# Local attention in a two-block transformer kernel: scores over 64 rows against scores over 128 rows with zeros

**Profiler page.** The page is one execution under the profiler, slowest core; times in us unless marked ns, Lnnn a source line. Parts: engine busy times, 40 slices in busy tenths (PEclk is TensorE's granted clock), DMA queues, the critical chain, the costliest instruction groups (busy, mean ns, idle before and its releaser), DMA issues.

```text
span 4349.2 us, 52574 instructions
## 1 busy us (share of the span) xinstructions
PE 3903.0 (90%) x22131; PEld 3264.4 (75%) x22131; DVE 1646.4 (38%) x2827; ACT 1406.1 (32%) x2205; POOL 1157.0 (27%) x717
## 2 busy tenths in 40 slices
PE   6989877999997888888799989999978878998999
PEld 4867656888876677776688878888867765687888
DVE  3344562112126655656422231111348844222123
ACT  4223333212125322232332342221345534343223
POOL 2011012121122314233423341121323422243323
PEclk8989998999998898989799979999989987898999
DMA  4221123333341020110333332222232210143333
GB/s 143 78 70 35 49 88 111 102 102 97 102 125 55 20 58 28 50 39 30 97 112 106 104 105 64 63 64 63 83 96 59 63 41 10 54 123 105 97 97 107
DMA packets 471925, 336.69 MB, mean 77 GB/s; under 512 B 17529, under 2 KB 445579, under 8 KB 471691
## 3 DMA queue, kind: packets, MB, share of 16 engines
q1 hardware_dynamic: 471691, 333.34, 25.9%
HBM read 331.20 MB, written 2.10 MB: 77 GB/s over the span
## 4 chain that ended last, share of the span: by engine, by line
PE 75%; DVE 11%; ACT 4%; DMA 4%; POOL 3%; issue 3%; SPq 0%; POOLq 0%; DVEq 0%; ACTq 0%
PE PS L107 73%; DVE A L124 2%; DVE A L132 2%; PE PS L115 2%; POOL RWr L124 1%; POOL TM L124 1%; DMA RW<-in_mod_w 1%; ACT RWH L121 1%; DMA RW<-in_ffn_w_in 1%; DVE TM L132 1%; POOL A L124 1%; DVE SM L144 1%; DVE TM L124 1%; ACT A L118 0%; DVE HT L129 0%
## 5 line engine op out<-in xcount | busy, mean ns | idle before, releaser
L124 POOL TENSOR_TENSOR RWr<-RW,RWH 128x1024 fp32r<-128x1024 f32 (+3 forms) x320 | 733.1, 2293 | 2451.9 <-ACT RWH L121 2440.1
L107 PE MATMUL PS<-HTH,RWH 128*128 128x512 f32 (+3 forms) x3376 | 1220.9, 362 | 68.6 <-POOL RWr L124 27.0
L107 PE MATMUL PS<-HTr,RWH 128*128 128x512 f32 (+3 forms) x3376 | 1195.1, 354 | 0.0
L107 PE MATMUL PS<-HTH,RWr 128*128 128x512 f32 (+3 forms) x3376 | 1193.1, 353 | 0.0
L107 PE MATMUL PS<-Ar,RWH 128*128 128x512 f32 (+1 forms) x3264 | 841.0, 349 | 33.8 <-POOL RWr L124 16.4
L107 PEld LDWEIGHTS PS<-HTH,RWH 128*128 128x128 f32 (+2 forms) x3376 | 652.1, 193 | 188.3 <-issue 74.8
L107 PEld LDWEIGHTS PS<-HTH,RWr 128*128 128x128 f32 (+2 forms) x3376 | 650.6, 193 | 88.5 <-issue 2.8
L107 PEld LDWEIGHTS PS<-HTr,RWH 128*128 128x128 f32 (+2 forms) x3376 | 652.3, 193 | 84.3 <-issue 3.1
L121 ACT ACTIVATE RWH<-RW 128x1024 fp32r<-128x1024 f32 (+2 forms) x475 | 477.0, 1007 | 668.5 <-DMA RW<-in_ffn_w_out 257.8
L107 PEld LDWEIGHTS PS<-Ar,RWH 128*128 128x128 f32 x3264 | 581.1, 197 | 128.1 <-issue 24.2
L107 PE MATMUL PS<-Ar,RWr 128*128 128x512 f32 (+1 forms) x1632 | 562.8, 345 | 0.0
(11 more groups left out here) (178 smaller groups left out, 3802.2 us busy)
## 6 DMA issues: line engine op xcount, KB each, us to landing
RW<-in_ffn_w_in SPq DMA_DIRECT2D x176, 512.0 KB, 3.9
RW<-in_mod_w SPq DMA_DIRECT2D x96, 512.0 KB, 4.2
RW<-in_w_ada SPq DMA_DIRECT2D x72, 512.0 KB, 3.6
RW<-in_ffn_w_out SPq DMA_DIRECT2D x64, 512.0 KB, 3.7
RW<-in_ffn_w_out SPq DMA_DIRECT2D x64, 384.0 KB, 3.2
RW<-in_mix_w_in SPq DMA_DIRECT2D x41, 512.0 KB, 3.8
RW<-in_ssd_w_in SPq DMA_DIRECT2D x40, 512.0 KB, 3.9
RW<-in_ev_w_in SPq DMA_DIRECT2D x24, 512.0 KB, 4.6
```

The source lines that it names most:

```text
L107: return self._ins(self.real and self.real.matmul(o, l, r, start=start, stop=stop, skip_group_check=True))
L124: return self._ins(self.real and self.real.tensor_tensor(out=o, in0=i0, in1=i1, op=op))
```

**Starting point.**

| quantity | value |
|---|---|
| time before, median of 3 runs | 4341.41 us (4334.81 to 4348.99) |
| profiled execution: time, span | 4351.0 us, 4349.2 us |
| TensorE (PE) busy, share of the span | 3903.0 us, 90% |
| VectorE (DVE) busy | 1646.4 us, 38% |
| ScalarE (ACT) busy | 1406.1 us, 32% |
| GpSimd (POOL) busy | 1157.0 us, 27% |
| mean granted TensorE clock | 0.925 |
| first scores of the window stage | from 3579.32 us |

**Reference program.**

```python
def window_attention(q, k, v, kc, vc, sink):
    ...
    kb, vb = band(k), band(v)
    ...
    s_band = jnp.einsum('bkgnqd,bknsd->bkgnqs', qb, kb).astype(jnp.float32) * scale
    s_band = jnp.where(valid, s_band, NEG_INF)
    s_ctx = jnp.einsum('bkgnqd,bksd->bkgnqs', qb, kc).astype(jnp.float32) * scale
    sink_b = sink.astype(jnp.float32).reshape(KVH, G)[None, :, :, None, None, None]
    p = softmax_with_sink(jnp.concatenate([s_band, s_ctx], axis=-1), sink_b).astype(v.dtype)
    o = (jnp.einsum('bkgnqs,bknsd->bkgnqd', p[..., :3 * BLOCK], vb)
         + jnp.einsum('bkgnqs,bksd->bkgnqd', p[..., 3 * BLOCK:], vc))
    ...
```

**Change tried.** The keys are kept in two tiles instead of one. The first has the keys in rows 0 to 63 and zeros in rows 64 to 127, the second has zeros above and the keys below. A score product now reads all 128 rows: the queries of both heads against the tile that holds zeros on the rows of the other head. VectorE fills the zeros at the start of the stage, and the copies of the keys out of the product's bank and the last rotary addition are each split into two operations over 64 rows. The number and the columns of the score products stay.

```diff
@@ -2887,9 +2887,11 @@
         self.wt = [x.rearrange("p (x j n) -> p x j n", x=5, j=4) for x in (TM[:, 0:2560], early)]
         self.WM = al(256).rearrange("p (d n) -> p d n", d=2)
         self.q = al(2048).rearrange("p (m t) -> p m t", t=512)
-        self.kk = al(1536).rearrange("p (m t) -> p m t", t=768)
+
+        self.kk = al(3072).rearrange("p (b m t) -> p b m t", b=2, t=768)
         self.vv = al(1536).rearrange("p (c v d n) -> p c v d n", c=6, v=2, d=2)
         self.es = (al(640), TM[:, 2560:3200], TM[:, 3200:3840], TM[:, 3840:4480])
+        assert at[0] <= 18432
         self.SK = k.sink
         self.st = tuple(k.dst[:, 8 * i:8 * i + 8] for i in range(3))
         self.units = [(n, 4 * kv + j) for kv in range(2) for n in range(4) for j in range(4)]
@@ -2969,14 +2971,14 @@
             p.mm(pv[:, 0:512], k.perm, self.raw, True, True).then_inc("pe.win", "rope", i)
         elif step == "score":
             n, h = self.units[a[0]]
-            r, kv = slice(64 * (h % 2), 64 * (h % 2) + 64), h // 4
-            lq = self.q[r, h // 2, n * 128:n * 128 + 128]
+            kk, lq = self.kk[:, h % 2, h // 4, :], self.q[:, h // 2, n * 128:n * 128 + 128]
             pv = k.banks.take(p, 2, "win", "score", *a)
+            p.wait_ge("v.win_zero", 0)
             p.wait_ge("v.win_rope", max(h // 2, 1))
             for x, c in self.keys(n)[:-2]:
                 at = 128 * x if x < 2 else 512
-                p.mm(pv[:, at:at + 128], lq, self.kk[r, kv, c * 128:c * 128 + 128], True, True)
-            p.mm(pv[:, 640:896], lq, self.kk[r, kv, 512:768], True, True).then_inc("pe.win", "score", *a)
+                p.mm(pv[:, at:at + 128], lq, kk[:, c * 128:c * 128 + 128], True, True)
+            p.mm(pv[:, 640:896], lq, kk[:, 512:768], True, True).then_inc("pe.win", "score", *a)
         elif step == "wt":
             n, _ = self.units[a[0]]
             pv = k.banks.take(p, 2, "win", "wt", *a)
@@ -3017,7 +3019,9 @@
                 s.wait_ge("v.win_rope", {5: 4, 0: 5}.get(i, i - 1))
             s.wait_ge("pe.lin", "win", "lin", i)
             if i > 3:
-                s.copy(self.kk[:, i - 4, 512:768], pv[:, 512:768])
+                for b in range(2):
+                    r = slice(64 * b, 64 * b + 64)
+                    s.copy(self.kk[r, b, i - 4, 512:768], pv[r, 512:768])
             s.act(self.raw, pv[:, 0:512], ACT.Copy, scale=0.125 if i < 4 else 1.0).then_inc("s.win_in", "raw", i).frees(
                 "win", "lin", i)
         elif step == "exp":
@@ -3062,9 +3066,12 @@
 
     def vector(self, v, step, *a):
         k = self.k
-        if step == "rope":
+        if step == "init":
+            v.wait_ge_all("win.start")
+            v.ms(self.kk[64:128, 0, :, :], 0.0)
+            v.ms(self.kk[0:64, 1, :, :], 0.0).then_inc("v.win_zero", 0)
+        elif step == "rope":
             i, = a
-            dst = self.q[:, i, :] if i < 4 else self.kk[:, i - 4, 0:512]
             v.wait_ge_all("win.start")
             v.wait_ge("in.win", 0)
             if i != 4:
@@ -3073,7 +3080,13 @@
             v.tt(self.rt, k.banks.of("win", "rope", i)[:, 0:512], self.SI, ALU.mult).then_inc("v.step").frees("win", "rope", i)
             v.tt(self.raw, self.raw, self.CO, ALU.mult).then_inc("v.step")
             v.wait_ge("v.step")
-            v.tt(dst, self.raw, self.rt, ALU.add).then_inc("v.win_rope", i)
+            if i < 4:
+                v.tt(self.q[:, i, :], self.raw, self.rt, ALU.add).then_inc("v.win_rope", i)
+            else:
+                for b in range(2):
+                    r = slice(64 * b, 64 * b + 64)
+                    made = v.tt(self.kk[r, b, i - 4, 0:512], self.raw[r, :], self.rt[r, :], ALU.add)
+                made.then_inc("v.win_rope", i)
         elif step == "score":
             t, = a
             n, h = self.units[t]
```

**Forecast.** TensorE was taken to set the pace in attention, often at half clock. Savings of 24 and 8 us, about a third kept back, left 22 us, against perhaps 2 us of side work: 4321 us, range 4298 to 4346 us.

**Effect.** The kernel needs nearly the same time, 0.48% less.

The kernel after takes 4322.43 us (median of 8 runs, 4315.40 to 4337.12) against 4345.25 us before (median of 8 runs); the ratio is 0.9952, with an interval of 0.9936 to 0.9968. It is faster by 0.5%, or 22.8 us, and the interval of the ratio spans 14 to 28 us. The time lies within the range and 1.4 us from the forecast. One slow execution, of 5561.09 us at a mean granted clock of 0.642, belongs to the run with one narrow product in each unit further down, and no ratio counts it.

A forecast was written before the change was run, and what follows sets the result against it.

The forecast's parts named there:

- That the clock goes up when the products fill all rows: Attention scores: filling 128 rows, 64 with zeros, can lift TensorE's clock; low to high saves 1.36 us per unit, 43.5 at most.
- That a score costs the same at a given clock: Score products on TensorE: with count and columns unchanged, 128 rows cost the same as before; only the clock can change.
- the sum: Attention stage: 24 us and 8 us saved, a third kept back leaving 22 us, less 2 us side work; 4321 us forecast.
- the clock's term: Attention on TensorE: 24 us from a low-clock share of 0.55, plus 8 us for value products; 22 us left after other engines.
- 24 us for scores and transposes: Attention's 32 units: saving if the low-clock share of 0.55, from a mean clock of 0.72 over 3600 to 3700 us, goes.
- 8 us for value products: Attention's value products: they begin less often at the low clock, saving an estimated 8 us more.
- That the other engines keep about a third of the gain back: Attention: the VectorE, ScalarE and GpSimd chain then sets the pace and keeps about a third back, leaving 22 us.
- The side work ahead of the first score: Before the first score: two zero fills, two more rotary additions, two more ScalarE copies; 4 to 5 us, perhaps 2 on path.
- The other outcome that the prediction named: Attention: clock answers to gaps and short products, not rows; nothing saved, fills and copies delay the first score: 4346 us; no separate chance.

**Why the prediction was right, and where a step of it failed.**

The main cause: the score products over 64 rows did not lift TensorE's clock (0.50 through a dense block of 20.7 us), and over 128 rows, half of them zeros, they did (1.00 in the block behind it). In the attention loop (from the first scores to the last group of value products) the granted clock rose from 0.76 to 0.89 and TensorE's busy time fell from 131.1 to 104.0 us; the loop went from 153.6 to 136.8 us. With only the first product of each unit put back to 64 rows, which keeps as many changes between 64 and 128 rows as before, the clock stayed at 0.89 and the loop took 143.2 us. So 10.4 of the 16.7 us come from the clock. The other 6.4 us come from changes of height that no longer happen. Each loop is one trace, and two traces of the same loop differed by 2.5 us.

- That the clock goes up when the products fill all rows: right. TensorE ran 24 products over 64 rows without a gap for 20.7 us, and the clock stayed at 0.50; in the block of 24 over 128 rows behind it, it rose to 1.00. TensorE was busy for the whole of both blocks (20.00 of 20.00 us and 5.00 of 5.00 us in the stretches shown), so its busy time alone does not tell them apart.
- That a score costs the same at a given clock: wrong, this is the step that failed. Scores and transposes of one turn took 1.66 us before and 1.32 us after at the same granted clock of 1.00. Before, where TensorE goes from scores over 64 rows to transposes over 128, the weight load began together with the first transpose; after, it began 0.21 us ahead, under the last score product. In a block of products of the two heights in turn each took 0.63 us, against 0.44 us in a row of one height: 0.19 us for each change, two changes a turn. In the loop that came to 6.4 us, a term that the sum did not have. What TensorE does in the 0.19 us no run shows.
- The size of the clock's term: too high. The sum had 24 us for scores and transposes and 8 us for value products, 32 us of TensorE's work, of which 22 us were to stay after the other engines took about a third. The clock took 15.3 us off TensorE's work (131.1 to 115.8 us, with the first product of each unit still over 64 rows) and 10.4 us off the loop. The sum took the low level's share as 0.55, from 100 us of the loop, and let all of it go. Its 8 us for value products had no row behind them; in the traces the eight groups, the last one behind the loop among them, took 46.9 us before and 38.9 after, 8.0 us less. By the granted clock of the whole loop the low level had a share of 0.48 before (a clock of 0.76 between levels of 0.50 and 1.00) and still 0.22 after (0.89): TensorE is idle between turns, and behind some of these waits the clock was at the low level, as with a group of transposes that took 1.22 us behind a wait of 2.03 us, where another such group took 0.74 us.
- That the other engines keep about a third of the gain back: right. TensorE's work in the loop shrank by 27.1 us and the loop by 16.7, so that 38% was kept back; of the clock's part alone it was 32% (15.3 and 10.4 us). The waits for the rows that GpSimd scales grew from 14.6 to 24.6 us. In a group at a granted clock of 1.00 two of the turns stayed at 3.3 to 3.4 us, although their products were shorter.
- The side work ahead of the first score: 2 us forecast, 0.9 us in the trace. With the score products alone put back to 64 rows, and the zeros and split copies kept, the kernel took 1.0003 times the time of before (0.9986 to 1.0020).
- The sum: that it came within 1.4 us of the measured time is luck. A clock term that was too high and a price of changes that was missing made up for each other in part, 20 us forecast for the stage against 16.6 in the traces; the rest lies outside the stage. The medians differ by 22.8 us, the traces by 21.6, of which the stage accounts for 16.6 (16.7 and 0.8 less, 0.9 more). The profiled execution after was 4.6 us ahead when the stage began, in work that is the same in both kernels. In the five traces the stage begins between 3511 and 3525 us, so such a lead is spread between executions and not shown to come from the change.

The other outcome that the prediction named, that the clock answers to gaps and short products and not to rows, so that nothing is saved, did not come about: the count and the columns of the products are the same in both kernels, and TensorE is idle in the loop for longer after (32.8 us) than before (22.4 us), at the higher clock. Gaps may matter as well; how much they take of the loop after, whose clock is below 1.00, was not tried.

**What to carry to other kernels.**

Where products contract over only 64 rows and TensorE sets the pace, look at the granted clock beside the busy share: where it is fully busy at 0.50, filling the other rows, with zeros if need be, may double the rate at no cost in columns (products of 256 columns in a row took 0.86 us each at 0.50 and 0.44 us at 1.00). Look also at whether the weight load behind a product starts before or together with the next product; where heights alternate, each change cost 0.19 us here. Then expect the chain of the other engines to take part of the gain back: here 38% of the work that TensorE saved.

**What the runs showed of the hardware that was not expected.**

- Dense products over 64 rows left the clock where they found it: at 0.50 for 20.7 us when they came upon a low clock, and at 1.00 for all of 10.55 us when products over 128 rows had lifted it before.
- Zeros on half of the rows of one operand did not keep the clock down: the kernel after has the keys on 64 of 128 rows, and in a dense block of its products over 128 rows the clock still rose to 1.00.
- A block in which products over 64 and 128 rows took turns stayed at 1.00 for 15 us, with 0.19 us lost at each change.
